# The down projection of a ConvFFN in three one-pass products per matmul

### What is the reference?

```
h = _rmsnorm(x, p['norm_ffn_w']) * (1 + scale_f) + shift_f
up = (h @ p['ffn_w_up']).reshape(B, rows, L // rows, 2 * D_FF)
up = _dwconv2d(up, p['ffn_conv_w'], p['ffn_conv_b']).reshape(B, L, 2 * D_FF)
a, val = jnp.split(up, 2, axis=-1)
x = x + gate_f * ((jax.nn.silu(a) * val) @ p['ffn_w_down'])
```

### What does the change do?

For the down projection the weights of a unit are split into a high part (ScalarE copy to fp32r) and a low part (a subtraction, on GpSimd for the first two units and on VectorE for the other ten), in two buffers of each. The gated values are split by ScalarE and GpSimd as they are made. TensorE computes hi x hi, hi x lo and lo x hi. A weight slot is free for the next load once its unit has been split, and not once TensorE has used it.

```diff
@@ -43,6 +43,7 @@
 PK = HEADS * NT
 STEPS = JF // 2
 DOWN_ROWS = ((0, 8), (8, 16), (16, JF))
+DOWN_LO_AFTER = (JF - 5, JF - 3)
 
 
 
...
+split_product = product
...
@@ -2272,8 +2286,33 @@
             for sem, first in ((up_done, UP_UNIT), (out_done, OUT_UNIT), (block_done, 0)):
                 if first <= u < DOWN_UNIT:
                     return sem, 2 * (u - first + 1)
-            m, t = divmod(u - DOWN_UNIT, len(DOWN_ROWS))
+            return down_lo_done, u - DOWN_UNIT + 1
+
+        def down_used(e):
+
+            m, t = divmod(e, len(DOWN_ROWS))
             return (down_done, 2 * (m + 1)) if t == 2 else (down_part, 2 * m + t + 1)
+
+        def down_width(e):
+            a, z = DOWN_ROWS[e % len(DOWN_ROWS)]
+            return 256 * (z - a)
+
+        def split_down_hi(act, e):
+
+            u, n = DOWN_UNIT + e, down_width(e)
+            wait_unit(act, u)
+            if e >= 2:
+                act.wait_ge(*down_used(e - 2))
+            nc.scalar.activation(down_hi[:, e % 2, 0:n], mem["strip"]["weights"][:, u % SLOTS, 0:n], ACT.Copy).then_inc(down_hi_done, 1)
+
+        def split_down_lo(eng, e):
+
+            u, n = DOWN_UNIT + e, down_width(e)
+            eng.wait_ge(down_hi_done, e + 1)
+            if e == 2:
+                eng.wait_ge(down_lo_done, 2)
+            eng.tensor_tensor(down_lo[:, e % 2, 0:n], mem["strip"]["weights"][:, u % SLOTS, 0:n], down_hi[:, e % 2, 0:n].bitcast(F32),
+                              ALU.subtract).then_inc(down_lo_done, 1)
 
         def rows_of(a, width):
 
@@ -2482,11 +2521,22 @@
                     step.do(gtt(seen_sum, seen_sum, by_query(prob[:, c, :, seen(d, c)]), ALU.add))
             pool.sem_inc(seen_summed, 1)
 
+            def split_gated_lo(n):
+
+                pool.wait_ge(gated_hi, n + 1)
+                gtt(g_lo[:, n, :], g[:, n, :], g_hi[:, n, :].bitcast(F32), ALU.subtract).then_inc(gated_lo, 1)
+
             for n in range(JF):
                 i, j = n // 2, n % 2
                 pool.wait_ge(up_conved, 4 * i + 3 + j)
                 pool.wait_ge(silued_up, n + 1)
                 gtt(g[:, n, :], acc[:, (4 * i + 2 + j) % 8, :], acc[:, (4 * i + j) % 8, :], ALU.mult).then_inc(gated, 1)
+                if n >= 2:
+                    split_gated_lo(n - 2)
+                if n in DOWN_LO_AFTER:
+                    split_down_lo(nc.gpsimd, DOWN_LO_AFTER.index(n))
+            for n in range(JF - 2, JF):
+                split_gated_lo(n)
 
         @blk.tensor
         def _(pe):
@@ -2648,12 +2698,16 @@
 
             for m in range(4):
                 for t, (a, z) in enumerate(DOWN_ROWS):
-                    u = DOWN_UNIT + 3 * m + t
-                    pe.wait_ge(gated, z)
+                    e = 3 * m + t
+                    pe.wait_ge(gated_lo, z)
+                    pe.wait_ge(down_lo_done, e + 1)
                     if t == 0:
                         pe.wait_ge(up_conved, 4 * STEPS - 6 + 2 * m)
+                    wh, wl = cols(down_hi[:, e % 2, :], 256), cols(down_lo[:, e % 2, :], 256)
                     for j in range(2):
-                        ins = product(down_bank(2 * m + j), u, j, lambda k: g[:, a + k, :], z - a, first=t == 0, last=t == 2)
+                        on = slice(P * j, P * j + P)
+                        ins = split_product(nc, [down_bank(2 * m + j)], lambda k: wh[:, k, on], lambda k: wl[:, k, on],
+                                            lambda k, _: g_hi[:, a + k, :], lambda k, _: g_lo[:, a + k, :], range(z - a), t == 0, t == 2)
                         if t == 2:
                             ins.then_inc(down_done, 1)
                     if t < 2:
@@ -2740,10 +2794,26 @@
                     a = acc[:, (4 * i + j) % 8, :]
                     A(a, a, ACT.Silu).then_inc(silued_up, 1)
 
+            def split_gated_hi(n):
+
+                act.wait_ge(gated, n + 1)
+                A(g_hi[:, n, :], g[:, n, :], ACT.Copy).then_inc(gated_hi, 1)
+
             for i in range(STEPS):
                 up_centers(i, (0, 1))
+                if i == STEPS - 2:
+                    split_down_hi(act, 0)
                 up_centers(i, (2, 3))
                 up_silus(i)
+                if i:
+                    for j in range(2):
+                        split_gated_hi(2 * i - 2 + j)
+                if i == STEPS - 2:
+                    split_down_hi(act, 1)
+            for j in range(2):
+                split_gated_hi(JF - 2 + j)
+            for e in range(2, 4 * len(DOWN_ROWS)):
+                split_down_hi(act, e)
             for n in range(KD):
                 act.wait_ge(added, n + 1)
                 A(sq[:, n, 0:NO], xo[:, n, :], ACT.Square).then_inc(sq3, 1)
@@ -2914,6 +2984,8 @@
             for i in range(STEPS):
                 up_convs(i, (0, 1))
                 up_convs(i, (2, 3))
+            for e in range(2, 4 * len(DOWN_ROWS)):
+                split_down_lo(nc.vector, e)
             for n in range(KD):
                 dve.wait_ge(down_done, n + 1)
                 gate = mod[:, 40 + n, :]
```

More of the change, by code:

```diff
@@ L2183, in strip_tail @@
         q, x0, o = (ph.sb(n, [P, CH, NS]) for n in ("queries", "x0", "out_gates"))
+        values_at = nc.sbuf_base
         v = ph.sb("values", [P, NT, HEADS, HD])
+        values_end = nc.sbuf_base
         assert nc.sbuf_base <= mem["strip_at"], (nc.sbuf_base, mem["strip_at"])
@@ L2207, in strip_tail @@
         acc, _ = over("conv_acc", [P, 8, NO], keys_at)
+        g_at = at
         g, at = over("gated", [P, JF, NO], at)
@@ L2210, in strip_tail @@
         yo, at = over("y_out", [P, KD, NO], at)
+        down_hi, at = over("down_hi", [P, 2, UNIT], at, F32R)
+        down_lo, at = over("down_lo", [P, 2, UNIT], at, F32R)
         assert at <= z_end
+        g_lo, _ = over("gated_lo", [P, JF, NO], g_at, F32R)
+        g_hi, g_end = over("gated_hi", [P, JF, NO], values_at, F32R)
+        assert g_end <= values_end
         xs, _ = over("x_mixed", [P, KD, NS], gate_at)
@@ L2246, in strip_tail @@
         out_scaled = ph.sem("out_scaled")
+        down_hi_done, down_lo_done = ph.sem("down_weights_hi"), ph.sem("down_weights_lo")
+        gated_hi, gated_lo = ph.sem("gated_hi"), ph.sem("gated_lo")
         strip_in, back_in, tables_in = strip_loads
```

### What did one profiled run look like?

The page is one execution under the profiler, slowest core; times in us unless marked ns, Lnnn a source line. Parts: engine busy times, 40 slices in busy tenths (PEclk is TensorE's granted clock), DMA queues, the critical chain, the costliest instruction groups (busy, mean ns, idle before and its releaser), DMA issues. The chain is left out here.

```text
span 675.5 us, 10106 instructions; the slowest of 8 cores (666.7 to 675.5 us)
## 1 busy us (share of the span) xinstructions
PE 629.9 (93%) x4071; PEld 565.2 (84%) x4071; DVE 391.7 (58%) x881; ACT 206.0 (30%) x335; POOL 156.0 (23%) x140
## 2 busy tenths in 40 slices
PE   4599897899999999999999799999999999999995
PEld 1244897776778989999998799999897999999995
DVE  3386656931112342498898633955856888888212
ACT  3355597511212322233222451210123322222001
POOL 2342198622020211240000323454000001101000
PEclk9997898899999999999999958999999999999999
DMA  5999251469780105443426888992335767675840
GB/s 135 316 345 327 69 208 74 165 228 350 229 286 1 63 1 180 153 159 133 141 45 217 269 256 259 340 305 94 124 105 186 237 195 235 197 234 189 249 141 35
DMA packets 74278, 126.25 MB, mean 187 GB/s; under 512 B 5133, under 2 KB 62197, under 8 KB 68599
## 3 DMA queue, kind: packets, MB, share of 16 engines
q1 hardware_dynamic: 73795, 125.56, 57.5%
q10 hardware_dynamic: 436, 0.04, 0.0%
HBM read 110.30 MB, written 15.29 MB: 186 GB/s over the span
## 5 line engine op out<-in xcount | busy, mean ns | idle before, releaser
L2504 PE MATMUL psum<-strip_squares,strip_weights 128*128 128x180 f32 (+1 forms) x896 | 144.5, 324 | 0.9 <-DVE strip_squares L2888 0.8
L2504 PEld LDWEIGHTS psum<-strip_squares,strip_weights 128*128 128x128 f32 x896 | 142.2, 192 | 2.9 <-issue 1.6
L260 PE MATMUL psum<-head_big_hi,w_hi 128*128 128x256 f32 (+3 forms) x386 | 103.8, 336 | 3.3 <-POOL head_big_lo L679 3.3
L2905 DVE SCALAR_TENSOR_TENSOR strip_conv_acc<-psum,par,strip_conv_acc 128x120 f32<-128x120 f32 (+1 forms) x352 | 92.3, 340 | 17.7 <-ACT strip_conv_acc L2734 17.7
L264 PE MATMUL psum<-head_big_hi,w_lo 128*128 128x256 f32 (+3 forms) x386 | 100.5, 328 | 0.0
L262 PE MATMUL psum<-head_big_lo,w_hi 128*128 128x256 f32 (+3 forms) x386 | 100.4, 327 | 0.0
L260 PEld LDWEIGHTS psum<-head_big_hi,w_hi 128*128 128x128 f32 x386 | 67.6, 192 | 16.1 <-issue 12.5
L262 PEld LDWEIGHTS psum<-head_big_lo,w_hi 128*128 128x128 f32 x386 | 67.4, 192 | 4.2
L264 PEld LDWEIGHTS psum<-head_big_hi,w_lo 128*128 128x128 f32 x386 | 67.3, 192 | 4.3
L915 POOL TENSOR_TENSOR w_lo<-w_raw,w_hi 128x2048 fp32r<-128x2048 f32 (+1 forms) x6 | 28.1, 4680 | 104.0 <-ACT w_hi L1121 104.0
L2734 ACT ACTIVATE strip_conv_acc<-psum,par 128x144 f32<-128x144 f32 x44 | 20.8, 472 | 81.8 <-PE psum L2504 81.7
(11 more groups left out here) (338 smaller groups left out, 1025.8 us busy)
## 6 DMA issues: line engine op xcount, KB each, us to landing
strip_weights<-ffn_w_up SPq DMA_DIRECT2D x22, 1024.0 KB, 5.8
later_ada<-ada_w SPq DMA_DIRECT2D x16, 1024.0 KB, 8.8
filt_ada<-ada_w SPq DMA_DIRECT2D x8, 1024.0 KB, 14.3
w_raw<-w_in SPq DMA_DIRECT2D x8, 1024.0 KB, 8.0
strip_weights<-ffn_w_down SPq DMA_DIRECT2D x8, 1024.0 KB, 5.7
strip_weights<-w_in SPq DMA_DIRECT2D x6, 1024.0 KB, 12.8
rownorm_x<-x_sample SPq DMA_DIRECT2D x8, 512.0 KB, 10.8
scratch_kt<-kt_spec SPq DMA_DIRECT2D x4, 1024.0 KB, 4.3
```

What stands on the lines that cost most here:

```text
L260: ins = nc.tensor.matmul(out, wh, x_hi(k, i), start=begin, stop=False)
L2504: ins = nc.tensor.matmul(out, weight_block(u, k, j), x_of(k), start=first and k == 0, stop=last and k == n - 1)
L2905: ins = stt(out=out, in0=strip_grid(up_bank(n))[:, r0 + dy:r1 + dy, 1 + dx:1 + dx + OWN_W], scalar=tap_weight(i, loc, t), in1=out, op0=ALU ...
```

### How fast was the old version?

| | before |
|---|---|
| time, median of 3 runs | 680.15 us (678.6 to 681.24) |
| the profiled execution: time, span | 677.61 us, 675.5 us |
| TensorE (PE) matmul busy | 629.9 us, 93% |
| PE weight load busy | 565.2 us, 84% |
| VectorE (DVE), ScalarE (ACT), GpSimd (POOL) busy | 391.7, 206.0, 156.0 us |
| down projection's matmuls (line 2504, gated values) | 43.3 us |

### What was predicted before the run?

The prediction took TensorE to bound the kernel in the down projection: 680 us plus 17 for the matmuls' weight loads plus 1 for splits that show gave 698 us, taken as 697, range 676 to 704.

### Faster or slower?

The edit cost 2.5% of the run time.

The kernel became slower: 697.33 us median of 8 runs (696.62 to 698.56) against 680.14 us (678.6 to 682.42), a ratio of 1.025 with a 95% interval of 1.0234 to 1.0266. Runs disturbed by a lower granted clock on one die are left out of all times and ratios. The traces are of the slowest core, number 4 before and 1 after.

A forecast was written before the change was run, and what follows sets the result against it.

The forecast's parts named there:

- TensorE bounds the down projection: Down projection: 352 records of 176 fp32 matmuls take 43.3 us back to back, other engines nearly idle.
- narrow matmuls are paid by their loads: Down projection: weight load sets the spacing, three one-pass matmuls cost 345 ns against 246, 17 us more.
- a floor of 107 ns: Down projection: with this lower spacing per one-pass matmul, the added cost would be 14 us.
- halve the streaming: Down projection: by columns alone, three one-pass matmuls would halve the streaming of the fp32 matmul.
- the splits show for perhaps 1 us: Down projection: split chain hidden behind eight-row units (5.5 us), not six-row ones (4.1 us); perhaps 1 us shows.
- The split itself, put at 4.3 us: Down projection, full unit: ScalarE copy of 1.9 us, then VectorE subtraction of about 2.4 us.
- 698 us by the sum: Whole kernel: 680 + 17 + 1 us; the prediction took 697 us.
- the splits during the up projection are absorbed: Up projection: splits of gated values and first two units are absorbed by banks and idle engines.
- The strongest way to the other side: Down projection: short loads, about 62 ns a matmul, split chain limits; some 39 us, kernel about 676 us; no chance given.
- the way to 767 us: Down projection: narrow one-pass matmuls as slow as fp32 add 176 x 2 x 246 ns; no chance given.

### Why the prediction came out right, and which terms were mis-sized

The main cause: a one-pass matmul with 128 stationary columns didn't follow the one before in less than 112 ns, which is what its weight load is worth, and the change turned two loads per matmul into three. Before, an fp32 matmul of 144 columns had two loads, each hidden behind twice the streaming of a one-pass matmul (122.5 ns a record, 245 ns a matmul; with 180 columns, in the up projection, a record took 152.4 ns, so 36 columns more cost 30 ns or two cycles of 2.4 GHz each). After, three one-pass matmuls take 335 ns, although they stream for only 3 x 60 ns (an estimate at one column a cycle). 176 times the difference of 90 ns is 15.8 us of the 17.2 us that the kernel lost. In a kernel that left out ten of the twelve weight splits, loading only 64 of the 128 stationary columns brought the spacing from 112 to 68 ns and the time from 695.89 to 670.53 us; with two loads where there were three and the same columns streamed, a product took 243 ns in place of 335.

Point by point:

- That TensorE bounds the down projection, so that its matmuls are all on the path: right. The down projection grew from 43.1 to 60.9 us in the traces, 17.8 us, and the up projection before it and the last norm behind it kept their lengths within 0.1 us.
- That narrow matmuls are paid by their loads, 115 ns each, 17 us in all: right in kind, a little high in size. It was read from fp32 records of 40 columns, 115 ns apart, and from load records of equal length in both forms. Measured: 112 ns and, by the starts, 15.8 us. With 72 moving columns instead of 144 the spacing was still 111 ns at the full clock. Two side sums were off, with no effect on the forecast: a floor of 107 ns gives 13 us more and not 14, and three one-pass matmuls don't halve the streaming (3 x 62 ns against 246 ns leave three quarters).
- That the splits show for perhaps 1 us: right in kind, but this term of the sum was mis-sized, at about half of the measured one. There are three stops, each ahead of the eight-row unit that follows a six-row one, and, with those ten splits left out, the down projection took 59.0 us in place of 60.9. The split itself, put at 4.3 us, was well sized: 1.92 us on ScalarE and 2.29 us on VectorE. (In proportion to its columns the subtraction would be 2.59 us; the 2.4 us took some fixed cost off without saying so.) Left out were the handoffs between the engines: ScalarE began 0.26 us after TensorE had gone on to the six-row unit (635.51 to 635.77 us), and TensorE began 0.10 us after the subtraction's end. So the whole way took 4.60 us against the 4.02 us of a six-row unit, 0.58 us a stop, where the prediction had 4.3 against 4.1. The two errors of size nearly cancel, 1.6 us too much for the loads and 0.9 us too little for the stops. That 698 us by the sum and 697 us as taken met 697.33 us so closely is in part luck.
- That the splits during the up projection are absorbed: right, it took 112.8 us in both kernels.
- The strongest way to the other side, short loads and 62 ns a matmul, didn't come: at 144 columns the mean spacing with the full block loaded was 112 ns. Nor did the way to 767 us, a narrow one-pass matmul as slow as an fp32 one of 246 ns.

### What carries over to other kernels?

Count the weight loads beside the columns: with 128 stationary columns of one-pass (fp32r) weights a load was worth 112 ns at the full clock, so three passes paid 335 ns at 144 moving columns, and with 72 the spacing was no shorter. Using the same weights for two matmuls in a row saved no load. An fp32 matmul took 245 ns at 144 columns and 305 ns at 180. The one-pass matmuls of 256 columns in the front of the kernel before start 120 ns apart (18 spacings from 359.73 to 361.89 us), 360 ns for three. Continued in straight lines the two forms meet at some 205 moving columns (an estimate from these four numbers), and only above that should the three-pass form win; below it, the fp32 form stays, or two passes share a load by having their moving parts side by side (243 ns a product here). Before such a gain is counted, check the chain that feeds it: when the shared load made TensorE faster per unit than a copy and a subtraction in series (4.3 us), a gain of 16.2 us in the matmuls gave 5.8 us. TensorE's waits and a spell of the lower clock took 8.0 us of the down projection (1.9 us with three loads), and the end grew by 4.3 us, because the additions of the finished blocks stood behind all splits in VectorE's program, though six of the eight blocks were ready 10 us before.

### What did the runs show of the hardware that was not expected?

With 72 moving columns per matmul and full loads, the granted clock fell to 0.50 (1.2 GHz), on the slowest core at 630 us, and stayed there through the down projection on all eight cores, with TensorE shown busy 10.00 of every 10.00 us before and after the fall. The kernel took 744.98 us, 49 us more than the 695.89 us of the same matmuls with 144 columns. With 144 columns in the same spacing the clock stayed at 1.00 through the down projection, and also with 64 stationary columns and 68 ns between matmuls. So a busy share of 100% in the profile was no sign of the full clock. It was one execution, and why the clock fell isn't shown. The Trainium skill, TensorE: Matmul & The Clock Gate, section What's actually happening, says that the clock gate is throttled by default and that activity releases it, with 1.2 and 2.4 GHz as its two states. The two levels, 0.50 and 1.00, agree; here the throttled one came while the engine was shown busy without a gap. The spacing goes with the clock: 213 ns between the matmuls at half of it, 111 ns at all of it.
